# Output projection of a two-layer trunk: the norm of the finished half is hosted in smaller pieces

### Which function is being tuned?

```python
def run_layer(x, cvec, l, cache):
    ...
    y, new = mixer(h, cache, *mixer_weights[l])      # ends in concat([...]) @ w_out
    x = x + g1 * y
    h = _rms(x, norm_w[l, 1]) * (1.0 + sc2) + sh2
    x = x + g2 * _conv_ffn(h, ...)
```

### Which lines change?

The four hosted pairs each had one place, behind products 11, 12, 14 and 15 (of 16, the first being 1). Now the scaling and shift of pair i go behind product 9 + 2i, the differences, the high parts and the low parts of the plain operands behind product 10 + 2i, and the low parts of the differences behind product 11 + 2i (for the last pair behind the sixteenth). `total(0)` moves from behind the ninth product to between its two sides, and `root(0)` to before that product's square. At the start, ScalarE and VectorE convert the first y tile (in the first layer the first three turned blocks) before they split the first weights, and the second weights are split two tiles later.

```diff
--- before.py
+++ after.py
@@ -442,7 +442,9 @@
             b, m = divmod(q, KH)
             return acts[:, i, low, m, b * SIDE:(b + 1) * SIDE]
 
-        hosted = {KT + 2: 0, KT + 3: 1, KT + 5: 2, KT + 6: 3}
+        begun = {KT: 0, KT + 2: 1, KT + 4: 2, KT + 6: 3}
+        turned_in = {KT + 1: 0, KT + 3: 1, KT + 5: 2, KT + 7: 3}
+        ended = {KT + 2: 0, KT + 4: 1, KT + 6: 2, KT + 7: 3}
 
         with nc.Block() as block:
             @block.sync
@@ -533,28 +535,28 @@
                         act.wait_ge(diffed, 4 * q + n + 1)
                         act.activation(home(q, i, 0), diff[:, n, :], ACT.Copy).then_inc(hi_done, 1)
 
-                split_w(0)
                 if by_token:
-                    split_w(1)
                     for n, (k, i, m) in enumerate(quads):
                         act.wait_ge(turned, n + 1)
                         act.activation(y_of(0, k, i * P, (i + m) * P), ps[turn_banks[n % n_turn]][:, 0:m * P], ACT.Copy)\
                             .then_inc(y_hi_done, 1)
+                        if n in (NB - 1, 3 * NB - 1):
+                            split_w(n // NB // 2)
                 else:
                     for k in range(KT):
                         act.activation(y_of(0, k, 0, TOK), x_t[:, k, :], ACT.Copy).then_inc(y_hi_done, 1)
-                        if k == 0:
-                            split_w(1)
+                        if k in (0, 2):
+                            split_w(k // 2)
                 for v_ in range(OUT_TILES):
                     split_w(v_ + 2)
-                    square(v_)
                     if v_ == KT:
                         root(0)
-                    if v_ in hosted:
-                        q = hosted[v_]
-                        shift(q)
-                        high_plain(q)
-                        high_diff(q)
+                    square(v_)
+                    if v_ in turned_in:
+                        high_plain(turned_in[v_])
+                        high_diff(turned_in[v_])
+                    if v_ in begun:
+                        shift(begun[v_])
                 root(1)
                 shift(KH)
                 for q in range(KH, N_STEPS):
@@ -605,11 +607,11 @@
                     if v_ >= 3:
                         pe.wait_ge(x_added, v_ - 2)
                     for side in range(2):
+                        if v_ == KT and side == 1:
+                            total(0)
                         for k in range(KT):
                             last = multiply(v_, side, k)
                         last.then_inc(mm, 1)
-                    if v_ == KT:
-                        total(0)
                 pe.wait_ge(inverted, 1)
                 total(1)
 
@@ -662,44 +664,54 @@
                     dve.wait_ge(diffed, 4 * q + 3)
                     dve.tensor_tensor(diff[:, 3, :], c, diff[:, 2, :], ALU.subtract).then_inc(diffed, 1)
 
-                def low(q):
-                    for n, i in enumerate((Q11, Q21, Q22, T1, T3, T2, T4)):
+                def low_plain(q):
+                    for n, i in enumerate((Q11, Q21, Q22)):
                         dve.wait_ge(hi_done, ACTS * q + n + 1)
-                        if n == 6:
+                        dve.tensor_tensor(home(q, i, 1), plain(q, i), home(q, i, 0).bitcast(F32), ALU.subtract)\
+                            .then_inc(lo_done, 1)
+
+                def low_diff(q):
+                    for n, i in enumerate((T1, T3, T2, T4)):
+                        dve.wait_ge(hi_done, ACTS * q + n + 4)
+                        if n == 3:
                             dve.wait_ge(diffed, 4 * q + 4)
-                        source = plain(q, i) if n < 3 else diff[:, n - 3, :]
-                        dve.tensor_tensor(home(q, i, 1), source, home(q, i, 0).bitcast(F32), ALU.subtract)\
+                        dve.tensor_tensor(home(q, i, 1), diff[:, n, :], home(q, i, 0).bitcast(F32), ALU.subtract)\
                             .then_inc(lo_done, 1)
 
-                split_w(0)
                 if by_token:
-                    split_w(1)
                     for n, (k, i, m) in enumerate(quads):
                         dve.wait_ge(y_hi_done, n + 1)
                         dve.tensor_tensor(y_of(1, k, i * P, (i + m) * P), ps[turn_banks[n % n_turn]][:, 0:m * P],
                                           y_of(0, k, i * P, (i + m) * P).bitcast(F32), ALU.subtract).then_inc(y_lo_done, 1)
+                        if n in (NB - 1, 3 * NB - 1):
+                            split_w(n // NB // 2)
                 else:
                     for k in range(KT):
                         dve.wait_ge(y_hi_done, k + 1)
                         dve.tensor_tensor(y_of(1, k, 0, TOK), x_t[:, k, :], y_of(0, k, 0, TOK).bitcast(F32), ALU.subtract)\
                             .then_inc(y_lo_done, 1)
-                        if k == 1:
-                            split_w(1)
+                        if k in (0, 2):
+                            split_w(k // 2)
                 for v_ in range(OUT_TILES):
                     add(v_)
                     split_w(v_ + 2)
                     pile(v_)
-                    if v_ in hosted:
-                        q = hosted[v_]
-                        scale(q)
-                        differences(q)
-                        low(q)
+                    if v_ in ended and v_ not in turned_in:
+                        low_diff(ended[v_])
+                    if v_ in turned_in:
+                        differences(turned_in[v_])
+                        low_plain(turned_in[v_])
+                    if v_ in ended and v_ in turned_in:
+                        low_diff(ended[v_])
+                    if v_ in begun:
+                        scale(begun[v_])
                 scale(KH)
                 for q in range(KH, N_STEPS):
                     differences(q)
                     if q + 1 < N_STEPS:
                         scale(q + 1)
-                    low(q)
+                    low_plain(q)
+                    low_diff(q)
 
 
 G_SLOTS = 4
```

### What does the profiler show before the change?

One profiled execution on the slowest core, in us unless ns is written; L12 is line 12 of the kernel. 1 busy time (PEld: TensorE's weight loads), 2 busy tenths in 40 slices (PEclk: granted clock), 3 DMA queues, 4 the chain that ended last, 5 costly groups with the idle time before them and its releaser, 6 DMA issues. The chain is left out here.

```text
span 3510.6 us, 57657 instructions
## 1 busy us (share of the span) xinstructions
PE 3229.8 (92%) x23164; PEld 2962.4 (84%) x23164; DVE 1869.0 (53%) x3213; ACT 1414.8 (40%) x2414; POOL 500.5 (14%) x442
## 2 busy tenths in 40 slices
PE   5999897889599999999889998999975999999998
PEld 3998755669499999999679996877775999999998
DVE  4321275445777777633523102677747777777432
ACT  4353114774543333322426313455536333333322
POOL 0001372000122222000000011111100322220000
PEclk8999998999799999999999998999987999999999
DMA  5124341004112221544544313222142222222643
GB/s 224 37 77 174 140 179 34 2 13 171 65 63 76 76 76 64 171 160 145 220 169 151 135 49 138 81 79 94 38 144 80 75 76 76 76 76 97 204 161 124
DMA packets 149881, 376.12 MB, mean 107 GB/s; under 512 B 23472, under 2 KB 82864, under 8 KB 141552
## 3 DMA queue, kind: packets, MB, share of 16 engines
q1 hardware_dynamic: 141456, 345.29, 28.4%
q0 software_dynamic: 8160, 27.14, 2.1%
HBM read 292.03 MB, written 80.35 MB: 106 GB/s over the span
## 5 line engine op out<-in xcount | busy, mean ns | idle before, releaser
L89 PE MATMUL ffn__pair<-hf__acts,ffn__w_hi 128*128 128x288 f32 x2464 | 726.9, 295 | 64.1 <-DVE ffn__w_lo L1032 64.1
L91 PE MATMUL ffn__pair<-hf__acts,ffn__w_hi 128*128 128x288 f32 x2464 | 728.9, 296 | 0.0
L90 PE MATMUL ffn__pair<-hf__acts,ffn__w_lo 128*128 128x288 f32 x2464 | 727.4, 295 | 0.0
L89 PEld LDWEIGHTS ffn__pair<-hf__acts,ffn__w_hi 128*128 128x128 f32 x2464 | 464.1, 188 | 65.8 <-DVE ffn__w_lo L1032 65.8
L90 PEld LDWEIGHTS ffn__pair<-hf__acts,ffn__w_lo 128*128 128x128 f32 x2464 | 464.1, 188 | 0.0
L91 PEld LDWEIGHTS ffn__pair<-hf__acts,ffn__w_hi 128*128 128x128 f32 x2464 | 464.0, 188 | 0.0
L89 PE MATMUL ffn__pair<-hf__acts 128*128 128x384 f32 x1056 | 354.8, 336 | 9.4 <-DVE hf__acts L1079 9.4
L90 PE MATMUL ffn__pair<-hf__acts 128*128 128x384 f32 x1056 | 354.4, 336 | 0.0
L91 PE MATMUL ffn__pair<-hf__acts 128*128 128x384 f32 x1056 | 354.3, 336 | 0.0
L1065 DVE SCALAR_TENSOR_TENSOR all__x_t<-all__x_t 128x127 f32<-128x127 f32 x352 | 271.3, 812 | 29.4 <-ACT all__x_t L934 29.2
L921 ACT ACTIVATE ffn__w_hi<-all__x_t 128x512 fp32r<-128x512 f32 x198 | 125.4, 634 | 381.3 <-PE ffn__pair L91 364.8
(11 more groups left out here) (350 smaller groups left out, 7026.5 us busy)
## 6 DMA issues: line engine op xcount, KB each, us to landing
hf__raw<-w_down SPq DMA_DIRECT2D x100, 512.0 KB, 3.6
ffn_g<-all__x_t SPq DMA_DIRECT2D x44, 576.0 KB, 3.2
ffn__raw_odd<-ffn_g SPq DMA_DIRECT2D x132, 192.0 KB, 3.7
hf__raw<-w_up SPq DMA_DIRECT2D x44, 512.0 KB, 4.7
in__ada_w<-w_ada SPq DMA_DIRECT2D x16, 1024.0 KB, 5.0
out__w_raw<-w_out SPq DMA_DIRECT2D x32, 512.0 KB, 3.6
n1a__ada_w<-w_ada SPq DMA_DIRECT2D x16, 1024.0 KB, 8.7
hm__raw<-w_t SPq DMA_DIRECT2D x27, 512.0 KB, 4.2
```

What stands on the lines that cost most here:

```text
L89: pe.matmul(out, w_hi, v_lo, start=first, stop=False)
L90: pe.matmul(out, w_lo, v_hi, start=False, stop=False)
L91: return pe.matmul(out, w_hi, v_hi, start=False, stop=last)
```

### How long did it take before?

| | |
|---|---|
| time, median of 3 (lowest to highest) | 3509.53 us (3507.4 to 3520.48) |
| the profiled execution: its time, its span | 3512.39 us, 3510.6 us |
| granted TensorE clock, mean | 0.955 of full speed |
| TensorE matmul busy | 3229.8 us (92%) |
| VectorE busy | 1869.0 us (53%) |
| ScalarE busy | 1414.8 us (40%) |
| TensorE, second layer's `out_norm`: wait of the first products for y (L89 <- L684) | 12.8 us |
| TensorE, second layer: wait of the last sums for the pile (L587 <- L641) | 8.1 us |
| TensorE, second layer: wait of the FFN's first matmul for its weights | 32.1 us |

### Faster or slower?

The edit saved 0.56% of the run time.

With the change the kernel took 3493.25 us (median of 6, 3487.57 to 3500.25) against 3514.66 us before (median of 6, 3507.40 to 3520.48): 21.4 us less, ratio 0.9944 with a 95% interval of 0.9923 to 0.9965. The profiled execution took 3490.47 us and spans 3488.7 us, 21.9 less than the span before.

The account below looks back on a forecast made before the run. TensorE was taken to set the pace until the hosted pairs, then ScalarE and VectorE. The spread's 16.4 us and the start's 4 made 20.4 off 3509.5, so 3489 us, range 3481 to 3498.

Parts of the forecast that it names:

- The last addition comes 10.4 us behind TensorE's pace: End of the second layer's projection: last addition 10.4 us late before; with pairs spread it comes near 2679.5, TensorE running through.
- A pair and two products: Products hosting norm pairs: VectorE needs at most 12.6 us for a pair and two products, against TensorE's 12.64.
- The chain behind the last addition: From last addition through square, pile, sums and root to scaling: estimated to grow by about 2 us.
- The spread: Each layer's hosted pairs, each over two products: net 8.2 us a layer, 16.4 in both.
- The sums inside the ninth product: Ninth product of the projection: sums are moved, not removed, and should be worth almost nothing.
- The start: Start of each projection: first y tiles converted while weights arrive, about 2 us each, 4 together.
- The way to a slower kernel: Six last products of each layer wait for weights, 2 us each, 24 us, about 3513 us; chance of slower 0.03.

### Why was the prediction right?

The forecast was 3489 us with a gain of 20.4; measured was 3493.25 with a gain of 21.4 against 3514.66 in the runs beside it, the kernel before having taken 3509.53 in the runs that the forecast started from. The main cause is VectorE in the last products of each projection, as forecast: its last addition of a product no longer comes 10.4 us behind TensorE's pace. With the pairs spread and nothing else changed, the kernel took 3492.74 us against 3511.38, and the stretch from the first projection weights to the FFN's first weight split fell by 9.1 us in the first layer and 9.3 in the second, of the 10.4 and 11.0 that the full change gave.

- *The last addition comes 10.4 us behind TensorE's pace, and the spread takes that away.* Right. With the spread alone VectorE's ninth to sixteenth addition took 45.20 us instead of 55.60, which is TensorE's pace with the sums. The spread does two things, and a run did each by itself. It changes the places: before, VectorE had 35.09 us of work from the eleventh to the sixteenth addition, where TensorE needs 31.6; with whole pairs merely moved behind products 9, 11, 13 and 15 the ninth to the sixteenth addition took 50.53 us, 5.1 less. And it cuts each pair: with the pairs cut but begun where they were, the same eight additions took 49.38 us, 6.2 less. Together the two would be 11.3; TensorE's pace allows 10.4, and that is what came.

  What the cut gives is for the smaller part the wait for the shift. Before, VectorE stood still 1.58 us within every pair while ScalarE applied the shift, 6.3 us for four pairs, as these rows of the kernel before show (VectorE, the differences of the first two pairs, idle time in brackets):

```profile
2653.44 0.46 DVE L658 TENSOR_TENSOR out__diff<-out__v 128x288 f32<-128x288 f32 x1 [1.59 <-ACT out__v L518]
...
2663.28 0.46 DVE L658 TENSOR_TENSOR out__diff<-out__v 128x288 f32<-128x288 f32 x1 [1.58 <-ACT out__v L518]
```

  With the change it waits just as long, 1.7 us in each of the first three pairs, for a weight split that ScalarE does after the shift. Most of what the cut gives is the second part of the last pair, which now stands behind the sixteenth product: with cut pairs VectorE's work from the ninth to the sixteenth addition is 35.4 us instead of 39.6, so that 4.2 of the 6.2 us are work that left this stretch, and 2.0 idle time. Behind the last addition VectorE had waited 5.4 us for the root; it does that work there now and waits 2.1. These shares are read from the rows, and no run moved the last pair's second part alone. That one looks for the gaps on the engine one optimizes for, and then for the semaphore that ends them, is the advice of the Trainium skill, Perfetto Trace Analysis, section Optimization Strategy. Here that leads to VectorE's 1.58 us ended by ScalarE's shift, a gap that changed its place more than it went away.
- *A pair and two products need at most 12.6 us of VectorE; it just fits.* Right, and nearly exact. These rows of the kernel after are VectorE's addition after product 11, the weight split after product 12 and the addition after product 13:

```profile
2635.09 0.94 DVE L633 SCALAR_TENSOR_TENSOR all__x_t<-out__bank,all__mods,all__x_t 128x288 f32<-128x288 f32 x2
...
2643.18 1.23 DVE L624 TENSOR_TENSOR hf__acts<-out__w_raw,hf__acts 128x1024 fp32r<-128x1024 f32 x1 [1.68 <-ACT hf__acts L494]
...
2647.69 0.94 DVE L633 SCALAR_TENSOR_TENSOR all__x_t<-out__bank,all__mods,all__x_t 128x288 f32<-128x288 f32 x2
```

  The additions stand 12.60 us apart, 10.9 of work and 1.7 of waiting for ScalarE, where TensorE needs 12.64 for two products. The forecast's figure held because it counted the wait within a pair, and a wait of that length remained.
- *The chain behind the last addition grows by about 2 us.* Right in kind, too large: from the last addition to the second half's first scaling it went from 7.81 to 9.20 us, 1.4 more. The last square waits for the last shift, which sets the last pile 0.45 us later after its addition (2.14 against 1.69), and the last pair's conversions delay the root's logarithm by the rest: it starts 0.98 us after the end of the sums (2670.87), where before it started 0.04 us after it. The rows of ScalarE after, where the first table load now ends later than the sums:

```profile
2668.87 1.67 ACT L536 ACTIVATE hf__acts<-out__diff 128x288 fp32r<-128x288 f32 x4 [0.20 <-DVE out__diff L660]
2670.55 1.28 ACT L509 ACT_TABLE_LOAD   x1
2671.85 0.89 ACT L509 ACTIVATE out__inv<-out__bank,all__eps 128x288 f32<-128x288 f32 x2
2672.76 1.28 ACT L512 ACT_TABLE_LOAD   x1
2674.05 0.68 ACT L512 ACTIVATE out__inv<-out__inv 128x576 f32<-128x576 f32 x1
```

  The Trainium skill, ScalarE: Activation LUTs, section What ACT_TABLE_LOAD costs, gives about 1283 ns for the load and about 1380 ns more for a drain. The load agrees (1.28 us); of a drain these rows show nothing, since the logarithm starts 0.02 us after the load ends.
- *The spread is worth 8.2 us a layer.* Mis-sized by 1 us: 9.1 and 9.3 alone. The forecast's own steps, 10.0 us at the last addition less 2 behind it, give 8.0; measured in the second layer were 10.4 less 1.0.
- *The sums inside the ninth product are worth almost nothing.* Right. Alone they made the stretches 0.23 us longer and 0.10 shorter. With the rest of the change they seem to cost about half a microsecond: the spread alone and the start alone add up to 11.0 and 11.5 us, the full change gave 10.4 and 11.0. Their root doesn't profit from the earlier sums, for ScalarE splits the next weights first, and that split waits for the ninth product's end.
- *The start is worth about 2 us a layer.* Right: 1.9 and 2.2 with the start alone, since y is converted while the weights are on their way.
- *The way to a slower kernel: a shift ahead of the weight splits makes TensorE wait.* It didn't happen. The splits did come later, by up to 1.7 us of VectorE's idle time behind each shift, but TensorE waited for no weights after the first product.

That the gain came out within 1 us is in part luck: over both layers the spread gave 2.0 us more than its 16.4, and the loss of 1.1 us that spread, start and sums have together was not forecast.

### What carries over to other kernels?

Work that is hosted under another engine's products should be spread over as many products as there are; here that gave about half. Cutting each piece gave the other half, by the rows mostly because the end of the last piece fell into a place where its engine had been idle. A wait for another engine that a cut removes may come back at the next thing that engine has to deliver, as the wait for the shift came back at the weight split; look for it there before it is counted as gained. When the engine that sets the pace is once reached, the rest of either measure is worth nothing. Measure a change of half a per cent on a stretch between two events of its own, since the rest of the kernel may move by as much as the change.

### What did the runs show that was not expected?

The code ahead of the change, the same instructions in every kernel, brought the first layer's projection weights to their issue at 768.91 us in one profiled execution and at 783.07 us in another, 14 us apart, while the stretch that follows, up to the first addition, took 22.39 to 22.99 us in the first layer of the five kernels that left it alone. Why the early part scatters was not looked into.
